# The second expert layer: 14 large experts share a step with 14 small ones, 39 steps for 46

## The chip, the cores and the metric

The kernel runs on one core of a Trainium2 chip. The metric is the device time of one execution in microseconds (us). A core has TensorE (matrix products, PE in the profile), VectorE (DVE), ScalarE (ACT), GpSimd (POOL), a queue SP that here issues most DMAs, and 16 DMA engines. A product reads weights (the stationary operand) and a moving operand and writes to PSUM banks; the number of weight columns is the number of PSUM partitions that it writes.

## The reference

Two transformer blocks on 512 tokens of width 1024. The change is in the second block's mixture of experts: every token chooses 6 of 64 experts, so 3072 assignments, 48 for an expert on average but unevenly. Each expert has gate and up weights of 1024 x 256 and down weights of 256 x 1024, in f32.

```
gate, idx = router(h)                        # 6 of 64 experts for each token
for e in experts:                            # its tokens only
    hb = silu(x[tok] @ w_gate[e]) * (x[tok] @ w_up[e])
    y[tok] += (hb @ w_down[e]) * gate[tok, e]
out = shared_expert(x) + y
```

## The kernel before

The stage is `sorted_experts_stage` (L1906 and below). The tables in `ExpertOrder` sort the experts by how many tokens chose them: four fixed experts (0 to 3) have the first four slots, whose weights can be loaded before the router is done; the others follow from most to fewest tokens. A slot is an expert's place in that order, a step the unit in which TensorE works on 128 rows (tokens).

`expert_steps` makes 46 steps of 64 slots: the 4 fixed slots and 24 more have a step of 128 rows each, and 36 share 18 steps in pairs, 64 rows each. Behind the four fixed ones, a pattern of seven steps (full, shared, full, shared, full, shared, full) is repeated six times. An expert's tokens must fit its rows: `vector` (L1460) adds 64 to the ranks of the experts with 64 rows, the largest rank is `m.most`, and if it passes 128 `overflow_stage` runs a loop over all 64 experts for the rest.

In step i TensorE's program does, in this order: turn the hidden rows of step i-1 (L1958); gate/up of step i, 8 chunks of the 1024 rows of the weights (L1970 for a full step, L1974 for a shared one, which makes two products per chunk, on columns 0 to 63 and 64 to 127 of the array, with the weights of two experts as moving operands); turn the gathered token rows of step i+1 (L1987); the list of tokens of step i+3 (L1996, L2001); down of step i-1, 2 halves of 2 chunks (L2015 full, L2020 shared). An f32 product appears as two records on PE and two weight loads on PEld. In a row, `128*64` means 128 partitions of weights by 64 columns, `128x512` the moving operand.

DVE makes the list's one-hot rows (L2058, L2062) a step ahead, the indices (L2049 to L2052), the hidden rows (L2035) and copies; ACT does the rest of the copies; POOL gathers token rows (L2119) and adds results to the output table in DRAM (L2278). Of a shared step the second expert's rows go to a second table, whose sums SP reads back (L2146) after the last shared step. SP issues the loads slot by slot in one queue: gate and up of slot n+2 (L1534) once the gate/up product of slot n-4 is done, then down of slot n (L1538) once the down product of slot n-4 is done. There are 6 buffers for gate/up and 4 for down.

Products elsewhere on which the prediction rests: L479 and L480, and L2372 and L2374, are pairs of one-column products (128 x 1 and 12 x 1 weights). In the first block's recurrence, `outputs(c)` (L552, L563) multiplies tiles of 64 by 64 and writes the PSUM partitions 0 to 63 for even chunks c and 64 to 127 for odd ones; behind it for c = 1 to 4 comes the pair L479, L480 on partition 0. L909 are attention products.

Of the kernel before, what the change touches and what calls it, by code (L numbers as in the profile page):

```python
# [4 lines left out]


# [11 lines left out]
ALU = mybir.AluOpType  # L18
# [3 lines left out]
P = 128  # L22
S = 512
T = S // P
D = 1024
KC = D // P
# [4 lines left out]
NO_TOKEN = 4096  # L31
# [3 lines left out]
FH = 2  # L35
# [1362 lines left out]

STATIC, FULL, SHARED = 4, 24, 18
FIXED = float(2 ** 20)  # L1400


def expert_steps():

    full = [(STATIC + n,) for n in range(FULL)]
    first = STATIC + FULL
    shared = [(first + 2 * n, first + 2 * n + 1) for n in range(SHARED)]
    steps = [(n,) for n in range(STATIC)]
    for n in range(6):
        a, b = full[4 * n:4 * n + 4], shared[3 * n:3 * n + 3]  # L1410
        steps += [a[0], b[0], a[1], b[1], a[2], b[2], a[3]]
    return steps


class ExpertOrder:


    def __init__(self, K, m):
        s = K.sem
        self.K, self.m = K, m  # L1420
        made, made_mm = s("order_tables_made"), s("order_products_made")
        self.beats_ready, self.slots_ready, self.rank_ready, self.ids_ready, self.turned_copied = ((made, n) for n in range(1, 6))
        self.place_mm, self.ids_mm, self.turn_mm, self.slot_mm = ((made_mm, n) for n in range(1, 5))
        self.made, self.made_mm = made, made_mm
        f = K.heads
        self.key_base, self.key, self.beats, self.light, self.count = (f[:, 5120 + 64 * n:5184 + 64 * n] for n in range(5))
        self.junk, self.slots, self.turned = f[:, 5440:5568], f[:, 5568:5696], f[:, 5696:6208]
        self.own, self.beaten, self.slot, self.last, self.number = (f[:, 6208 + n:6209 + n] for n in range(5))
        self.places = K.small[:, 768:896]
        self.scatter_base = K.small[:, 896:897]  # L1430
        self.ids = K.small[0:1, 900:964].bitcast(I32)
        flat = K.keep.rearrange("p t s -> p (t s)")
        self.both = flat[:, 512:1024].rearrange("p (t n) -> p t n", t=T)
        m.rank, m.gate = self.both[:, :, 0:64], self.both[:, :, 64:128]
        self.rank = m.chosen

    def constants(self, dve, step):
        K = self.K
# [4 lines left out]
        step(dve.tensor_scalar(self.last, self.number, 64.0, 64.0, ALU.is_ge, ALU.mult))  # L1443
        step(dve.tensor_scalar(self.scatter_base, self.last, float(S // 64), float(NO_TOKEN), ALU.mult, ALU.add))
# [62 lines left out]
class SortedWeights:  # L1507
# [32 lines left out]
    steps = expert_steps()  # L1540
    slots = [slot for step in steps for slot in step]
    step_of = [i for i, step in enumerate(steps) for _ in step]

# [52 lines left out]
HALF = P // 2  # L1596
# [311 lines left out]
def sorted_experts_stage(K, m, weights):  # L1908
# [5 lines left out]
    s = K.sem  # L1914
    f = K.heads
    order = weights.order
# [8 lines left out]
    b_list, b_xt, b_au, b_ht, b_y = K.bank[0], K.bank[1:3], K.bank[3:5], K.bank[5], K.bank[6:8]  # L1925
    rows = (slice(0, HALF), slice(HALF, P))

# [7 lines left out]
    lower = K.big[:, 8192:12288].rearrange("p (t d) -> p t d", t=T)  # L1935
    last_shared = max(i for i, step in enumerate(steps_of) if len(step) == 2)
    first_n = [weights.step_of.index(i) for i in range(N)]
    steps = range(-4, N + 1)
    has = lambda i, d: 0 <= i + d < N

    def gate_up_places(i):
        return [(n % weights.GATE_UP, 32 * (n // weights.GATE_UP + 1))
                for n in range(first_n[i], first_n[i] + len(steps_of[i]))]

    def down_places(i):
        return [(n % weights.DOWN, 16 * (n // weights.DOWN + 1)) for n in range(first_n[i], first_n[i] + len(steps_of[i]))]

    with nc.Block(no_gpsimd_drain=True) as block:
        @block.tensor
        def _(pe):  # L1950
            for i in steps:
# [8 lines left out]
                if has(i, 0):  # L1960
# [7 lines left out]
                    for c in range(KC):  # L1968
                        if len(places) == 1:
                            mm = pe.matmul(b_au[b][:, :], xt[:, b, P * c:P * c + P], gu[places[0][0]][:, :, c, :], start=c == 0,  # L1970
                                           stop=c == KC - 1)
                        else:
# [16 lines left out]
                if has(i, 3):  # L1989
                    b, slots = (i + 3) % 2, steps_of[i + 3]  # L1990
                    pe.wait_ge(listed, i + 4)
                    if i >= -2:
                        pe.wait_ge(idx_ready, 3 * i + 9)
                    for t in range(T):
                        if len(slots) == 1:
                            mm = pe.matmul(b_list[:, 0:5], onehot[:, b, t, :], m.parts[:, t, slots[0], 0:5], start=t == 0,  # L1996
                                           stop=t == T - 1)
                    if len(slots) == 2:
                        for n, part in enumerate(rows):
                            for t in range(T):  # L2000
                                mm = pe.matmul(b_list[part, 0:5], onehot[:, b, t, part], m.parts[:, t, slots[n], 0:5],  # L2001
                                               start=t == 0, stop=t == T - 1)
                    mm.then_inc(list_mm, 1)
                if has(i, -1):
# [7 lines left out]
                    for half in range(2):  # L2012
                        for j in range(FH):
                            if len(places) == 1:
                                mm = pe.matmul(b_y[half][:, :], hidt[:, b, P * j:P * j + P],  # L2015
                                               dn[places[0][0]][:, j, 512 * half:512 * half + 512], start=j == 0,
                                               stop=j == FH - 1)
                            else:
                                for n, part in enumerate(rows):
                                    mm = pe.matmul(b_y[half][part, :], hidt[:, b, P * j + HALF * n:P * j + HALF * n + HALF],  # L2020
                                                   dn[places[n][0]][:, j, 512 * half:512 * half + 512], start=j == 0,
                                                   stop=j == FH - 1)
                    mm.then_inc(y_mm, 1)

        @block.vector
        def _(dve):
            step = K.dve.on(dve)
            for i in steps:
# [14 lines left out]
                if has(i, 3):  # L2043
                    if i >= 3:
                        dve.wait_ge(scattered, 16 * (i - 2))
                    q = (i + 3) % 6
                    base = order.scatter_base if len(steps_of[i + 3]) == 2 else float(NO_TOKEN)
                    dve.wait_ge(list_mm, i + 4)
# [4 lines left out]
                if has(i, 4):  # L2053
                    b, slots = i % 2, steps_of[i + 4]
                    if i >= -2:
                        dve.wait_ge(list_mm, i + 3)
                    if len(slots) == 1:
                        dve.tensor_tensor(onehot[:, b, :, :], order.places.unsqueeze(1).broadcast_to([P, T, P]),  # L2058
                                          order.rank[:, :, slots[0]:slots[0] + 1].broadcast_to([P, T, P]),
                                          ALU.is_equal).then_inc(listed, 1)  # L2060
                    else:
                        dve.tensor_tensor(onehot[:, b, :, :].rearrange("p t (n s) -> p t n s", n=2),  # L2062
                                          order.places[:, HALF:P].unsqueeze(1).unsqueeze(1).broadcast_to([P, T, 2, HALF]),
                                          order.rank[:, :, slots[0]:slots[0] + 2].unsqueeze(3).broadcast_to([P, T, 2, HALF]),
                                          ALU.is_equal).then_inc(listed, 1)
# [1075 lines left out]
def second_experts(K):  # L3141
    m, I = K.m2, K.I
    sorted_experts_stage(K, m, K.moe2)
    overflow_stage(K, "moe2", m, I["w_exp_gate_2"], I["w_exp_up_2"], I["w_exp_down_2"], first=P, place=1, largest=S + HALF,
                   acc=K.acc2_dram)
# [73 lines left out]
```

## Time and profile before

| | |
|---|---|
| median of 3 runs | 1922.39 us (1920.13 to 1923.73) |
| profiled execution | 1921.57 us, its span 1919.8 us |
| busy | PE 1711.6 us (89%), DVE 649.2, ACT 470.4, POOL 497.1 |
| mean granted clock of TensorE | 0.938 of full speed |
| expert stage, first to last gate/up product | 1259.41 to 1859.49 us |

Times in rows are us from the start of the span. Busy time of an engine is the union of its records; the ends of matmuls are modelled, so spacings are read from starts.

### The profile page before, as it was taken

Reading aid. Unit: us, or ns where it says so; the run is one execution under the profiler, and the core shown is the slowest. Engines: PE = TensorE matmul, PEld = TensorE weight load, DVE = VectorE, ACT = ScalarE, POOL = GpSimd, SP = SyncE. Lnnn points to the kernel's source line nnn. Section 1 sums busy time; section 2 is a strip of 40 time slices with the busy share of each in tenths; the row PEclk is TensorE's granted clock in tenths of the full one; section 3 lists DMA queues with packets and bytes.
Section 4 is the critical chain, followed back from the end, with each engine's and each line's share of the span. In section 5 each row is a group of like instructions: output and inputs, shape, how many; then the busy total and the mean of one; then the engine's idle time right before and its main releaser. Section 6 shows DMA issues by size and latency. Waiting matters only on the chain. (4 is left out here: it accounts for less than half of the span.)

```text
span 1919.8 us, 20836 instructions
## 1 busy us (share of the span) xinstructions
PE 1711.6 (89%) x7286; PEld 956.4 (50%) x7286; DVE 649.2 (34%) x1621; ACT 470.4 (25%) x1012; POOL 497.1 (26%) x399
## 2 busy tenths in 40 slices
PE   6989999899999968999999969979998998999990
PEld 3434446763333326677778756444443443444440
DVE  1775416441111116651644234512212121212115
ACT  2412217321111105652742222111111111111111
POOL 4997807001111106740200000012211111121110
PEclk9799999989999988999999989989999999999995
DMA  5353410558999943512212264459999999999953
GB/s 197 132 186 110 164 56 5 220 178 343 405 406 404 400 140 137 177 65 88 94 45 88 90 247 191 174 191 323 380 385 383 371 363 357 391 349 382 335 208 137
DMA packets 114355, 446.16 MB, mean 232 GB/s; under 512 B 22372, under 2 KB 28916, under 8 KB 76872
## 3 DMA queue, kind: packets, MB, share of 16 engines
q1 hardware_dynamic: 96360, 411.13, 55.2%
q0 software_dynamic: 17856, 33.61, 7.0%
q8 instruction: 62, 1.02, 0.2%
q14 instruction: 45, 0.37, 0.1%
q10 hardware_dynamic: 32, 0.04, 0.0%
HBM read 431.00 MB, written 47.77 MB: 249 GB/s over the span
## 5 line engine op out<-in xcount | busy, mean ns | idle before, releaser
L2278 POOL DMA_INDIRECT acc_scratch<-heads,small x62 | 98.4, 1586 | 268.2 <-DVE heads L2071 148.9
L459 PE MATMUL bank<-big,h_cols 128*128 128x512 f32 x320 | 143.2, 602 | 0.3 <-ACT heads L609 0.3
L1974 PE MATMUL bank<-big,heads 128*64 128x512 f32 x384 | 132.5, 614 | 4.8 <-DMA h_cols<-in_w_exp_up_dram 2.4
L2035 DVE SCALAR_TENSOR_TENSOR heads<-heads,small,bank 128x256 f32<-128x256 f32 x46 | 22.1, 480 | 339.1 <-ACT heads L2091 339.1
L1970 PE MATMUL bank<-big,heads 128*128 128x512 f32 x304 | 135.6, 599 | 1.0 <-issue 1.0
L2119 POOL DMA_INDIRECT heads<-h_scratch,small x46 | 47.7, 1036 | 331.6 <-DVE small L2052 322.8
L1174 PE MATMUL bank<-causal,ident 128*128 128x512 f32 x178 | 92.8, 671 | 15.9 <-PEq L177 15.9
L817 POOL TENSOR_SCALAR junk_and_spare<-junk_and_spare,cond 128x512 f32<-128x512 f32 x56 | 97.5, 1741 | 5.5
L459 PEld LDWEIGHTS bank<-big,h_cols 128*128 128x128 f32 x320 | 59.9, 192 | 76.6 <-issue 76.1
L2091 ACT ACTIVATE heads<-bank 128x256 f32<-128x256 f32 x46 | 17.7, 384 | 314.5 <-PE bank L1970 179.8
L1970 PEld LDWEIGHTS bank<-big,heads 128*128 128x128 f32 x304 | 57.1, 193 | 65.9 <-issue 65.9
L1113 PE MATMUL bank<-big_parts,x_res_parts 128*128 128x512 f32 x224 | 88.6, 396 | 0.0
L1652 PE MATMUL bank<-big,heads 128*64 128x512 f32 x352 | 82.5, 623 | 5.9 <-DMA big<-in_w_exp_up_dram 5.1
L2020 PE MATMUL bank<-h_rows,heads 128*64 128x512 f32 x144 | 66.7, 703 | 16.4 <-issue 16.4
L2071 DVE COPY heads<-bank 128x512 f32<-128x512 f32 x46 | 31.8, 692 | 144.7 <-PE bank L2020 85.0
L2103 ACT ACTIVATE heads<-bank 128x512 f32<-128x512 f32 x46 | 27.5, 597 | 208.6 <-PE bank L2020 99.7
L2108 POOL MEMSET heads<- 128x2048 f32 x1 | 1.8, 1804 | 284.4 <-POOLq L1194 284.4
L820 POOL TENSOR_TENSOR h_rows<-h_rows,junk_and_spare 128x512 f32<-128x512 f32 x56 | 74.2, 1325 | 4.7
L1174 PEld LDWEIGHTS bank<-causal,ident 128*128 128x128 f32 x178 | 36.0, 213 | 67.9 <-issue 67.9
L1703 DVE SCALAR_TENSOR_TENSOR heads<-heads,small,bank 128x256 f32<-128x256 f32 x16 | 7.7, 480 | 176.4 <-ACT heads L1748 176.4
L1987 PEld LDWEIGHTS bank<-ident,heads 128*128 128x128 f32 x368 | 47.2, 192 | 37.3 <-issue 27.6
L1112 PE MATMUL bank<-big_parts,x_res_parts 128*128 128x512 f32 x160 | 63.4, 396 | 2.0 <-DVE big_parts L1097 2.0
(487 smaller groups left out, 3545.4 us busy)
## 6 DMA issues: line engine op xcount, KB each, us to landing
big<-in_w_exp_gate_dram SPq DMA_DIRECT2D x65, 1024.0 KB, 14.3
big<-in_w_exp_up_dram SPq DMA_DIRECT2D x65, 1024.0 KB, 29.1
h_rows<-in_w_exp_down_dram SPq DMA_DIRECT2D x40, 1024.0 KB, 25.7
big<-in_w_in_dram SPq DMA_DIRECT2D x13, 2048.0 KB, 9.2
junk_and_spare<-in_w_mod_dram SPq DMA_DIRECT2D x24, 1024.0 KB, 5.2
big<-in_w_exp_down_dram SPq DMA_DIRECT2D x24, 1024.0 KB, 24.7
junk_and_spare<-in_w_exp_gate_dram SPq DMA_DIRECT2D x16, 1024.0 KB, 16.6
junk_and_spare<-in_w_exp_up_dram SPq DMA_DIRECT2D x16, 1024.0 KB, 30.6
```

Of the source, the lines that this page charges most:

```text
L459: mm = pe.matmul(out, lhsT, rhs, start=c == 0, stop=c == len(lhs_rhs) - 1)
L817: ins = pool.tensor_scalar(acc if first else w[:, c, :], w[:, c, :], cond, None, ALU.mult)
L820: ins = pool.tensor_tensor(acc, acc, w[:, c, :], ALU.add)
L1112: pe.matmul(banks[t][:, :], a_high, high, start=c == 0, stop=False)
L1113: pe.matmul(banks[t][:, :], a_high, low, start=False, stop=False)
L1174: pe.matmul(bank[:, :], K.ident[:, :], K.causal[:, :], start=True, stop=True)
L1652: mm = pe.matmul(b_au[b][part, :], xt[:, b, P * c + HALF * n:P * c + HALF * n + HALF], gu[places[n]][:, :, c, :], start=c == 0, stop=c == ...
L1970: mm = pe.matmul(b_au[b][:, :], xt[:, b, P * c:P * c + P], gu[places[0][0]][:, :, c, :], start=c == 0, stop=c == KC - 1)
L1974: mm = pe.matmul(b_au[b][part, :], xt[:, b, P * c + HALF * n:P * c + HALF * n + HALF], gu[places[n][0]][:, :, c, :], start=c == 0, stop=c ...
L2020: mm = pe.matmul(b_y[half][part, :], hidt[:, b, P * j + HALF * n:P * j + HALF * n + HALF], dn[places[n][0]][:, j, 512 * half:512 * half + ...
L2119: pool.indirect_dma_start(out=xg[:, b, :], out_offset=None, in_=K.h_dram, in_offset=bass.IndirectOffsetOnAxis(idx[:, q:q + 1], 0), bounds_ ...
L2278: return pool.indirect_dma_start(out=acc, out_offset=bass.IndirectOffsetOnAxis(at, 0), in_=rows, in_offset=None, bounds_check=acc.shape[0] ...
```

## The change

There are now three kinds of shared rows. Of the 60 sorted slots the first 10 have 128 rows, the next 14 (large) 96, the next 22 (middle) 64, the last 14 (small) 32. A mixed step holds a large and a small expert, an even step two middle ones. 4 + 10 + 14 + 11 = 39 steps; behind the four fixed ones a pattern of seven (two shared, a full, three shared, a full) is repeated five times, in which mixed and even steps alternate until the even ones are used up. 96 rows are made of a column tile of 64 and one of 32, so each chunk of a mixed step has products on 64, 32 and 32 columns.

```diff
-STATIC, FULL, SHARED = 4, 24, 18
+STATIC, FULL, LARGE, MIDDLE = 4, 10, 14, 22
+ROWS = {WHOLE: [slice(0, P)], MIXED: [slice(0, 3 * QUARTER), slice(3 * QUARTER, P)], EVEN: [slice(0, P // 2), slice(P // 2, P)]}
 def expert_steps():
-    full = [(STATIC + n,) for n in range(FULL)]
-    first = STATIC + FULL
-    shared = [(first + 2 * n, first + 2 * n + 1) for n in range(SHARED)]
-    steps = [(n,) for n in range(STATIC)]
-    for n in range(6):
-        a, b = full[4 * n:4 * n + 4], shared[3 * n:3 * n + 3]
-        steps += [a[0], b[0], a[1], b[1], a[2], b[2], a[3]]
+    full = [((STATIC + n,), WHOLE) for n in range(FULL)]
+    large = STATIC + FULL
+    middle, small = large + LARGE, large + LARGE + MIDDLE
+    mixed = [((large + n, small + n), MIXED) for n in range(LARGE)]
+    even = [((middle + n, middle + MIDDLE - 1 - n), EVEN) for n in range(MIDDLE // 2)]
+    shared = [step for n in range(LARGE) for step in mixed[n:n + 1] + even[n:n + 1]]
+    steps = [((n,), WHOLE) for n in range(STATIC)]
+    for n in range(FULL // 2):
+        a, b = full[2 * n:2 * n + 2], shared[5 * n:5 * n + 5]
+        steps += [b[0], b[1], a[0], b[2], b[3], b[4], a[1]]
     return steps
+def row_tiles(part):
+    if part.stop - part.start == 3 * QUARTER:
+        return [slice(0, P // 2), slice(P // 2, 3 * QUARTER)]
+    return [part]
...
-        step(dve.tensor_scalar(self.light, K.bank[0][:, 0:64], float(STATIC + FULL), 64.0, ALU.is_ge, ALU.mult))
+        place = K.bank[0][:, 0:64]
+        step(dve.tensor_scalar(self.light, place, float(STATIC + FULL), None, ALU.is_ge))
+        for first in (STATIC + FULL + LARGE, STATIC + FULL + LARGE + MIDDLE):
+            step(dve.scalar_tensor_tensor(out=self.light, in0=place, scalar=float(first), in1=self.light, op0=ALU.is_ge, op1=ALU.add))
+        step(dve.tensor_scalar(self.light, self.light, float(QUARTER), None, ALU.mult))
...
+    def tiles(i):
+        return [(n, tile) for n, part in enumerate(ROWS[steps_of[i][1]]) for tile in row_tiles(part)]
...
                     for c in range(KC):
-                        if len(places) == 1:
...
-                            for n, part in enumerate(rows):
-                                mm = pe.matmul(b_au[b][part, :], xt[:, b, P * c + HALF * n:P * c + HALF * n + HALF],
-                                               gu[places[n][0]][:, :, c, :], start=c == 0, stop=c == KC - 1)
+                        for n, tile in tiles(i):
+                            mm = pe.matmul(b_au[b][tile, :], xt[:, b, P * c + tile.start:P * c + tile.stop],
+                                           gu[places[n][0]][:, :, c, :], start=c == 0, stop=c == KC - 1)
...
-                        dve.tensor_tensor(onehot[:, b, :, :].rearrange("p t (n s) -> p t n s", n=2),
...
+                    for slot, part in zip(steps_of[i + 4][0], ROWS[steps_of[i + 4][1]]):
+                        held = part.stop - part.start
+                        dve.tensor_tensor(onehot[:, b, :, part], order.places[:, P - held:P].unsqueeze(1).broadcast_to([P, T, held]),
+                                          order.rank[:, :, slot:slot + 1].broadcast_to([P, T, held]),
                                           ALU.is_equal).then_inc(listed, 1)
```

The list and the down product go through `tiles(i)` in the same way. The constants of the tables get a second base for the rows that go to the second table (from row 96 in a mixed step), which is two small DVE instructions more. The overflow loop's largest count becomes 608.

## Rows read from the trace of the kernel before

**Rows 1.** The page's second part: busy tenths of TensorE and DMA in 40 slices.
```profile
PE   6989999899999968999999969979998998999990
...
DMA  5353410558999943512212264459999999999953
```

**Rows 2.** Windows: start:end, length, busy us and records of each engine, clock, DMA share, GB/s.
```profile
1256.60:1300.00 43.40, 42.40 (x138) 21.88 (x139) 9.34 (x25) 5.67 (x12) 7.23 (x6) 0.93 0.53 183
1300.00:1849.00 549.00, 505.59 (x2025) 230.53 (x2025) 113.86 (x282) 75.98 (x164) 106.62 (x81) 0.96 0.96 364
1372.00:1384.00 12.00, 12.00 (x45) 6.13 (x45) 2.85 (x7) 1.82 (x5) 2.63 (x2) 1.00 1.02 388
```

**Rows 3.** Timeline of a shared and a full step: start us, length us, engine, line.
```profile
1502.03 7.09 PE L1974 MATMUL bank<-big,heads 128*64 128x512 f32 x32
...
1511.24 0.68 DVE L2062 TENSOR_TENSOR heads<-small,keep_mask 128x512 bf16<-128x512 f32 x1
...
1513.89 7.03 PE L1970 MATMUL bank<-junk_and_spare,heads 128*128 128x512 f32 x16
...
1520.76 1.05 PE L1987 MATMUL bank<-ident,heads 128*128 128x128 f32 x8
...
1521.74 0.30 PE L2001 MATMUL bank<-keep_mask,heads 128*64 128x5 bf16 x8
```

**Rows 4.** Timeline, TensorE alone: gate/up products of steps 0, 4 and 45.
```profile
1259.41 1.19 PE L1970 MATMUL bank<-big,heads 128*128 128x512 f32 x1 [0.74 <-issue]
...
1305.14 1.02 PE L1970 MATMUL bank<-big,heads 128*128 128x512 f32 x2
...
1859.49 7.03 PE L1970 MATMUL bank<-junk_and_spare,heads 128*128 128x512 f32 x16
```

**Rows 5.** The page's sixth part, DMA issues: count, KB, median us to landing.
```profile
big<-in_w_exp_up_dram SPq DMA_DIRECT2D x65, 1024.0 KB, 29.1
```

**Rows 6.** Waits, 1256 to 1878: engine, line, releaser, total us, times, longest.
```profile
POOL heads L2119 <- DVE small L2052: 322.8, 44, 11.8
...
SPq L1538 <- PE bank L2020: 175.2, 17, 13.2
```

**Rows 7.** Timeline of a shared step's down product: two experts' tiles of 64 columns.
```profile
1523.77 0.61 PE L2020 MATMUL bank<-heads 128*64 128x512 f32 x1 [1.73 <-issue]
1523.78 0.64 PE L2020 MATMUL bank<-h_rows,heads 128*64 128x512 f32 x1
1524.22 0.59 PE L2020 MATMUL bank<-heads 128*64 128x512 f32 x1
```

**Rows 8.** Timeline, TensorE, in the second block's attention: three tile sizes in a row.
```profile
792.22 1.02 PE L2372 MATMUL bank<-keep_mask,ones 128*1 128x512 f32 x2
793.17 1.01 PE L2374 MATMUL bank<-shift,ident 12*1 12x512 f32 x2
794.11 1.77 PE L909 MATMUL bank<-heads 96*128 96x384 f32 x4
```

**Rows 9.** Timeline, weight loads, from tiles of 64 columns to the whole array.
```profile
1508.09 0.14 PEld L1974 LDWEIGHTS bank<-big,heads 128*64 128x64 f32 x2 [0.29 <-issue]
1509.04 0.63 PEld L1987 LDWEIGHTS bank<-ident,heads 128*128 128x128 f32 x5 [0.81 <-issue]
```

**Rows 10.** Timeline, TensorE, behind chunks 1 and 2 of the first block's recurrence.
```profile
179.72 0.65 PE L563 MATMUL bank<-shift,heads 64*64 64x128 f32 x5
180.29 0.59 PE L479 MATMUL bank<-h_rows,ones 128*1 128x512 f32 x1
...
198.00 0.65 PE L563 MATMUL bank<-shift,heads 64*64 64x128 f32 x7
198.58 0.59 PE L479 MATMUL bank<-h_rows,ones 128*1 128x512 f32 x1
```

**Rows 11.** Timeline, DVE, in the order tables.
```profile
1222.74 0.22 DVE L1460 TENSOR_SCALAR heads<-bank 128x64 f32<-128x64 f32 x1
...
1224.85 0.21 DVE L1465 CAST small<-bank 1x64 int32<-1x64 f32 x1 [0.97 <-PE bank L1487]
```

More of the change, by code:

```diff
@@ L1443, in constants @@
         step(dve.tensor_scalar(self.last, self.number, 64.0, 64.0, ALU.is_ge, ALU.mult))
-        step(dve.tensor_scalar(self.scatter_base, self.last, float(S // 64), float(NO_TOKEN), ALU.mult, ALU.add))
+        step(dve.tensor_scalar(self.scatter_base[EVEN], self.last, float(S // 64), float(NO_TOKEN), ALU.mult, ALU.add))
+        step(dve.tensor_scalar(self.own, self.number, float(3 * QUARTER), float(S), ALU.is_ge, ALU.mult))
+        step(dve.tensor_scalar(self.scatter_base[MIXED], self.own, float(NO_TOKEN), None, ALU.add))
         step(dve.tensor_scalar(self.last, self.last, 63.0, None, ALU.add))
@@ L1540 @@
     steps = expert_steps()
-    slots = [slot for step in steps for slot in step]
-    step_of = [i for i, step in enumerate(steps) for _ in step]
+    slots = [slot for taken, _ in steps for slot in taken]
+    step_of = [i for i, (taken, _) in enumerate(steps) for _ in taken]
     def first_downs(self, sp):
@@ L1935, in sorted_experts_stage @@
     lower = K.big[:, 8192:12288].rearrange("p (t d) -> p t d", t=T)
-    last_shared = max(i for i, step in enumerate(steps_of) if len(step) == 2)
+    last_shared = max(i for i, (slots, _) in enumerate(steps_of) if len(slots) == 2)
     first_n = [weights.step_of.index(i) for i in range(N)]
@@ L1939, in sorted_experts_stage @@
     has = lambda i, d: 0 <= i + d < N
+    listed_at = list(itertools.accumulate(len(slots) for slots, _ in steps_of))
+    def tiles(i):
+        return [(n, tile) for n, part in enumerate(ROWS[steps_of[i][1]]) for tile in row_tiles(part)]
     def gate_up_places(i):
         return [(n % weights.GATE_UP, 32 * (n // weights.GATE_UP + 1))
-                for n in range(first_n[i], first_n[i] + len(steps_of[i]))]
+                for n in range(first_n[i], first_n[i] + len(steps_of[i][0]))]
     def down_places(i):
-        return [(n % weights.DOWN, 16 * (n // weights.DOWN + 1)) for n in range(first_n[i], first_n[i] + len(steps_of[i]))]
+        return [(n % weights.DOWN, 16 * (n // weights.DOWN + 1)) for n in range(first_n[i], first_n[i] + len(steps_of[i][0]))]
     with nc.Block(no_gpsimd_drain=True) as block:
@@ L1989, in _ @@
                 if has(i, 3):
-                    b, slots = (i + 3) % 2, steps_of[i + 3]
-                    pe.wait_ge(listed, i + 4)
+                    b, slots = (i + 3) % 2, steps_of[i + 3][0]
+                    pe.wait_ge(listed, listed_at[i + 3])
                     if i >= -2:
                         pe.wait_ge(idx_ready, 3 * i + 9)
[L1994 to L2002, printed above, removed]
+                    for n, tile in tiles(i + 3):
+                        for t in range(T):
+                            mm = pe.matmul(b_list[tile, 0:5], onehot[:, b, t, tile], m.parts[:, t, slots[n], 0:5],
+                                           start=t == 0, stop=t == T - 1)
                     mm.then_inc(list_mm, 1)
@@ L2013, in _ @@
                         for j in range(FH):
-                            if len(places) == 1:
-                                mm = pe.matmul(b_y[half][:, :], hidt[:, b, P * j:P * j + P],
-                                               dn[places[0][0]][:, j, 512 * half:512 * half + 512], start=j == 0,
+                            for n, tile in tiles(i - 1):
+                                mm = pe.matmul(b_y[half][tile, :], hidt[:, b, P * j + tile.start:P * j + tile.stop],
+                                               dn[places[n][0]][:, j, 512 * half:512 * half + 512], start=j == 0,
                                                stop=j == FH - 1)
[L2018 to L2022, printed above, removed]
                     mm.then_inc(y_mm, 1)
@@ L2046, in _ @@
                     q = (i + 3) % 6
-                    base = order.scatter_base if len(steps_of[i + 3]) == 2 else float(NO_TOKEN)
+                    base = order.scatter_base.get(steps_of[i + 3][1], float(NO_TOKEN))
                     dve.wait_ge(list_mm, i + 4)
@@ L3143, in second_experts @@
     sorted_experts_stage(K, m, K.moe2)
-    overflow_stage(K, "moe2", m, I["w_exp_gate_2"], I["w_exp_up_2"], I["w_exp_down_2"], first=P, place=1, largest=S + HALF,
+    overflow_stage(K, "moe2", m, I["w_exp_gate_2"], I["w_exp_up_2"], I["w_exp_down_2"], first=P, place=1, largest=S + 3 * QUARTER,
                    acc=K.acc2_dram)
```

18 lines of the change are left out of this document (5 added, 13 removed).

## The prediction

> **What bounds the kernel now.** I read the page first: busy shares (TensorE 89%) and the slices of the span [rows 1]. From the 27th slice on the DMA digit is 9 beside TensorE's 8 and 9. The change touches only the second block's experts, so I read that stage by windows [rows 2]: from 1256.6 to 1300 us the DMA engines are half used (0.53), from 1300 to 1849 us their share is 0.96 at 364 GB/s, while TensorE is busy for 505.6 of 549 us. Two limits lie close together here, and which one is meant to give way decides everything.
>
> The stage has 46 steps. Their pace without a wait is read between the starts of two gate/up products: 1502.03 for a shared step to 1513.89 for a full one is 11.86 us [rows 3]; the others without a wait lie between 11.6 and 12.1, so I use 11.9. A shared step costs no more than a full one. The first gate/up product starts at 1259.41, the last at 1859.49 [rows 4]: 600.1 us for 45 intervals. 45 x 11.9 = 535.5, so 64.6 us of the stage are waits. The SP queue's waits and the long landings (29.1 us for a 1 MB load that at 364 GB/s takes 2.9) show what for: weights, 3 MB for each of 64 experts [rows 5, 6]. After the last gate/up start 60.3 us remain to the end of the span.
>
> So TensorE's sum is 535.5 us and the weights' stream makes it 600.1. The change takes steps away, not bytes: it can only gain in the 64.6 us if the stream gets better fed, and it must not make TensorE's sum longer than the stream.
>
> **Removed.** 46 steps become 39, so 38 intervals for 45: 7 x 11.9 = 83.3 us of TensorE's sum. With them go 7 gathers and 7 scatters on POOL, which is itself the waiting one (322.8 us for DVE, [rows 6]). The rows gathered and scattered in total stay the same (3072 assignments), and so do the loads.
>
> **Added: column tiles of three sizes in one step.** In 14 mixed steps each of the 8 chunks of gate/up and each of the 4 products of down is now a product on columns 0 to 63 and two on 32 columns each. An f32 product is two records at 0.43 us spacing: 16 records of the full step take from 1513.89 to 1520.76, 0.86 us a chunk [rows 3]. Two tiles of 64 cost the same 0.86, because they run beside one another: their starts lie 0.01 us apart, and the next pair of records comes 0.45 us later (0.43 in the five behind it) [rows 7]. The question is whether a tile of 64 and tiles of 32 do so too.
>
> The trace has no tile of 32 next to one of 64, but it has changes of size. L2372 uses one column (tile 128 rows x 32 columns), L2374 one column over 12 rows (32 x 32), L909 behind it the whole array. Each is a pair of records, and the next pair starts 0.95 and 0.94 us later, not 0.86 [rows 8]. The weight load, otherwise issued ahead of the running product every 0.43 us, waits too: from 64 columns to 128, L1987's load starts 0.95 us after the last of L1974 [rows 9]. These pairs overlap in the array, so they would have to wait anyway. One place doesn't. L563 in chunk 1 of the first block's recurrence writes partitions 64 to 127, that is columns 64 to 127; L479 behind it uses column 0. If disjoint columns of different sizes ran beside one another, L479 would start with L563's last products. It starts 0.57 us after the shown start of L563, and in chunks 2 and 4, where L563 is on columns 0 to 63 and overlaps, 0.58 us (chunk 4 like chunk 2) [rows 10]. In all three, L563's last matmul (0.27 long) starts 0.38 us into its row, streams for about 0.11 and is followed 0.08 us later. Disjoint or not makes no difference there; the change of size does. L479 has a wait of its own on a sum made earlier, but the gap before it is put down to issue, not to a releaser. One transition of that kind is thin evidence, and it goes from tiles of 64 rows by 64 columns to 128 by 32, but it is the only one and it points one way.
>
> By this a chunk of a mixed step is: the 64-column pair of records 0.86, a change 0.085, the two 32-column tiles beside one another 0.86, a change back 0.085: 1.89 us instead of 0.86. (8 + 4) x 1.03 = 12.4 us more in each mixed step; 14 x 12.4 = 173.6. The list product gets four records more (8 take 0.30 us, [rows 3]) and one change more: 0.15 + 0.085, 14 times is 3.3.
>
> Bounds of a chunk: below, 0.86 (everything beside one another). Above, by a change that waits for the modelled end of a matmul, 0.59 instead of 0.43 after its start: 0.165 more a change, 2.22 a chunk, 55 us more over 168 chunks. Further above, the two 32-column tiles one behind the other too: another 0.86 a chunk, 144 us; against that stands that equal tiles of 64 do run together [rows 7]. I take 1.89, the value of the transitions that the trace shows.
>
> The Trainium skill, "TensorEngine Tiling (Array Packing)", section Tiling Modes, says that changing the tiling mode, not merely the tile, drains TensorE. By that rule no chunk of a mixed step overlaps 64 and 32 columns, which is the 1.89 side; without it the sum would be the 0.86 side.
>
> **Waits that remain.** The mixed step has 11.9 + 12.4 + 0.2 = 24.5 us for the same two experts that a shared step must feed in 11.9, so the stream catches up there. A group of 7 steps held 10 experts and took (1859.49 - 1305.14) / 41 x 7 = 94.6 us (1305.14 is the start of step 4, [rows 4]): 9.46 us an expert, gaps included. The new group holds 12: 113.5 us of stream. TensorE's side is 83.3 plus 12.6 for each mixed step: 108.5 with two (two of the groups), 121 with three, 133.7 with four. Waits of 5 us twice, 10 in all; six buffers ahead carry some surplus over from the groups with three. I take 7, with 0 (the stream at the 388 GB/s of the 12 us window in [rows 2]) and 25 (latencies at every even step) as ends.
>
> **At nothing.** The one-hot rows become two DVE instructions instead of one (0.68 us, [rows 3]); DVE is busy 114 of the 549 us [rows 2], and the list is wanted one step later. If that cover were gone it would be 0.2 us a step. The order tables get two scalar instructions and three of the kind of L1460 (0.22): the 0.97 us in which DVE waits for the ids product takes them in; uncovered it is under 1 us, once [rows 11]. SP issues the same 3 loads an expert; a mixed step releases two buffers at once, like a shared one. The last two-expert step is again the last but one, so the final reads follow it as before; its longer down product is in the 173.6.
>
> **Sum.** -83.3 + 173.6 + 3.3 = +93.6 for TensorE; waits 64.6 go and 7 come: -57.6. Together +36.0. The profiled execution took 1921.57 us (span 1919.8 and 1.8 around it), 0.8 below the median 1922.39. 1921.6 + 36.0 = 1957.6, say **1958 us**.
>
> **Rivals.**
> 1. Tiles of different size do run beside one another (the other side of this forecast: faster). Place: the twelve chunks of a mixed step; decided at once by whether L479's case is general. For it: the 64-column pairs show that products on different columns run together, and nothing but one transition shows that size matters. Then TensorE's sum is 452 us and the stream bounds the whole stage: 12 experts a group at 9.46 us give 567 us for what took 568, no gain; at a DMA share of 1.02, which a 12 us window in the middle shows, for 0.96 it is 549 x 0.06 = 33 us less. I take half, 15: 1907 us.
> 2. A change of size costs more than 0.085, up to the wait for the modelled end: 55 us more, less the 7 of waits: 2006 us; halfway 1982. For it: the load that starts 0.5 us late [rows 9]. Against: the spacing of 0.94 and 0.95 in the two switches of [rows 8].
> 3. Changes cost nothing but the tiles still don't overlap: a chunk is 1.72, 168 x 0.17 = 29 us less, with waits of 20 in place of 7: 1942 us.
> 4. The 32-column tiles don't run together: 144 on top, 2095 us.
> 5. It doesn't do what it says: if an expert has more rows than its slot, the fallback loop over 64 experts runs and costs far over a thousand us. The reference's router for these inputs gives, behind the four fixed experts, 98 to 75 rows for the ten full slots, 74 to 58 for the large (room 96), 56 to 23 for the middle (64), 22 to 2 for the small (32). It fits everywhere.
>
> **How the numbers follow.** Forecast 0.60 (1946 to 1972 by the ends of the waits); rival 1: 0.17; rival 2: 0.12; rival 3: 0.08; rival 4 and anything above 2000: 0.03. The range leaves out rival 1 and the far end: **1938 to 2000**. A measurement of this kernel tells about 0.2% (4 us) from no change. Faster by more: 0.14 (rival 1 without its zero end); within: 0.04; slower: 0.82.
>
> **What would show it.** Right: the gate/up products of a mixed step take about 15 us, with 64-column and 32-column records in alternation, never starting together; the DMA share of the stage falls clearly below 0.96; TensorE hardly waits for weights. Wrong: 64- and 32-column records start within 0.05 us of one another and a mixed step takes 12 us (rival 1, then waits for the weights of both tables grow past 100 us); or alternation with gaps well over 0.1 us (rival 2).

## The result and the profile after

The changed kernel takes 1975.07 us (median of 4 runs, 1973.15 to 1976.34), the kernel before 1921.56 (4 runs, 1920.13 to 1923.73). The ratio is 1.0279, with an interval of 1.0266 to 1.0293: 53.5 us slower. The forecast was 1958 with 1938 to 2000. The profiled execution took 1973.15 us (span 1971.1), and the differences below are between spans, 51.3 us.

The page's second part, as [rows 1]: busy tenths of TensorE and DMA in 40 slices of the now longer span.

```profile
PE   6999999989999959999999699799999999999990
...
DMA  5353410668999854223023444578899999999723
```

From the 27th slice on TensorE is at 9 without a break. The windows say the same, as [rows 2]: start:end, length, busy us and records of PE, PEld, DVE, ACT and POOL, granted clock, DMA share, GB/s.

```profile
1300.00:1900.00 600.00, 600.00 (x2368) 186.26 (x2367) 98.07 (x259) 64.36 (x139) 88.20 (x67) 1.00 0.88 333
1372.00:1384.00 12.00, 12.00 (x59) 4.84 (x57) 2.90 (x10) 1.85 (x4) 2.62 (x2) 1.00 1.01 383
```

TensorE is busy in all 600 us at a granted clock of 1.00, and the DMA share fell from 0.96 to 0.88. The stage had two limits close together; now it has one, TensorE (kernel 7 below tests that). The second row is a reminder to read a stage and not a moment: 12 us in its middle still show a share of 1.01.

The timeline of TensorE, as [rows 4] and in place of the shared step of [rows 3]: start us, length us, engine, line, stationary tile, moving tile, records. It shows the first gate/up product of the stage, two chunks of the first mixed step with the start of a third, and the last gate/up product.

```profile
1257.39 5.13 PE L1993 MATMUL bank<-big,heads 128*128 128x512 f32 x6 [0.75 <-issue]
...
1304.15 1.62 PE L1993 MATMUL bank<-big,heads 128*64 128x512 f32 x3
1305.16 0.62 PE L1993 MATMUL bank<-h_cols,heads 128*32 128x512 f32 x1
1305.61 0.59 PE L1993 MATMUL bank<-big,heads 128*32 128x512 f32 x1
1305.62 0.59 PE L1993 MATMUL bank<-h_cols,heads 128*32 128x512 f32 x1
1306.14 1.62 PE L1993 MATMUL bank<-big,heads 128*64 128x512 f32 x3
1307.15 0.62 PE L1993 MATMUL bank<-h_cols,heads 128*32 128x512 f32 x1
1307.60 0.59 PE L1993 MATMUL bank<-big,heads 128*32 128x512 f32 x1
1307.60 0.59 PE L1993 MATMUL bank<-h_cols,heads 128*32 128x512 f32 x1
1308.12 0.64 PE L1993 MATMUL bank<-big,heads 128*64 128x512 f32 x1
...
1899.44 7.03 PE L1993 MATMUL bank<-junk_and_spare,heads 128*128 128x512 f32 x16
```

Read it by starts. The row at 1304.15 holds three records: the two of the 64-column tile and, merged with them because the operands have one name, the first of the large expert's 32-column tile. The small expert's 32-column product (from h_cols) starts at 1305.16, and so does the large one's. Those two tiles run side by side: 1305.61 and 1305.62. But they start 1.01 us after the 64-column tile, and the next chunk comes 0.98 us after them. A chunk is 1306.14 - 1304.15 = 1.99 us, the next 1.98, where two tiles of 64 took 0.86 [rows 3, 7].

The weight loads of the same chunk, as [rows 9]; in brackets the idle time of the weight loading before them.

```profile
1305.16 0.11 PEld L1993 LDWEIGHTS bank<-big,heads 128*32 128x32 f32 x1 [0.81 <-issue]
...
1306.14 0.19 PEld L1993 LDWEIGHTS bank<-big,heads 128*64 128x64 f32 x2 [0.84 <-issue]
```

Between loads of the same size there are 0.29 us of idling [rows 9]; in front of a load of another size there are 0.81 and 0.84 us, and that load starts together with its product (1305.16 and 1306.14 in both tables). That happens twice in every chunk. A product of the other size starts 1.01 - 0.43 = 0.58 us after the start of the last record before it on the way to 32 columns, and 0.98 - 0.43 = 0.55 us on the way back; the modelled length of a record is 0.59.

The waits of the stage, 1256 to 1930 us, as [rows 6]: engine, line, releaser, total us, times, longest.

```profile
DVE heads L2044 <- ACT heads L2096: 400.9, 39, 16.0
ACT heads L2096 <- PE bank L1993: 380.6, 39, 15.4
POOL heads L2124 <- DVE small L2061: 375.6, 37, 16.2
PEld bank L1993 <- issue: 266.5, 562, 0.8
```

Every other engine waits for TensorE or for one that does. No row names a DMA as TensorE's releaser in this stretch. The page's median landing of an up load, 29.1 us before [rows 5], is 19.3 now.

From the first gate/up product to the last it is 642.05 us for 38 intervals, 600.1 for 45 before. The tail behind it grew too. Four rows of the timeline of before and four of after: the scatter of the last two-expert step, SP's read of the lower sum, DVE's last addition to it, and SP's read for the output. First before:

```profile
1871.71 1.55 POOL L2278 DMA_INDIRECT acc_scratch<-heads,small  x1 [9.14 <-DVE heads L2071]
...
1875.74 1.76 SPq L2146 DMA_DIRECT2D big<-acc_scratch  x4
...
1894.38 1.23 DVE L2075 TENSOR_TENSOR x_res<-x_res,big 128x1024 f32<-128x1024 f32 x1
1897.75 2.80 SPq L3180 DMA_DIRECT2D h_rows<-acc_scratch  x4
```

and after:

```profile
1916.02 1.55 POOL L2283 DMA_INDIRECT acc_scratch<-heads,small  x1 [13.69 <-DVE heads L2076]
...
1922.10 1.76 SPq L2151 DMA_DIRECT2D big<-acc_scratch  x4
...
1941.50 1.23 DVE L2080 TENSOR_TENSOR x_res<-x_res,big 128x1024 f32<-128x1024 f32 x1
...
1948.00 2.53 SPq L3185 DMA_DIRECT2D h_rows<-acc_scratch  x4
```

The last gate/up start stands 60.35 us ahead of the span's end before, and 71.66 after. 4.4 of these 11.3 us are the mixed step's longer down product. From scatter to read it is 6.1 us for 4.0, from that read to DVE's first work on it 10.6 for 9.8, from the end of DVE's last addition to the final read 5.3 for 2.1, and from there to the end of the span 23.1 for 22.1.

The third of these has a releaser, in the waits of the SP queue from 1860 us on: TensorE's sequencer, at the start of the overflow stage's block (L2184, now L2189). Before and after:

```profile
SPq L2184 <- PEq L2184: 0.7, 1, 0.7
SPq L2189 <- PEq L2189: 3.8, 1, 3.8
```

**The ledger** of +51.3: seven steps less, -83.3 (45 - 38 intervals at 11.9); mixed steps, 642.05 - 38 x 11.9 = 189.9 in the intervals and 4.4 in the tail, +194.2, or 13.9 for each of 14; the 64.6 us by which the stage before exceeded its pace gone, -64.6; the rest of the tail, +6.9; a stage that began at 1257.39 and not 1259.41, -2.0 (that start lies between 1249.5 and 1261.2 in the profiled executions of these kernels). The 64.6 us were not all waits: from 1259.41 to 1859.49 TensorE was busy for 556.4 us and idle for 43.7, and the 20.9 us by which 556.4 exceeds 535.5 go with a granted clock of 0.96. Both parts are gone in the changed kernel.

### The profile page after: what moved, and what is told of

The parts are those of the page before. It is cut to its first block and busy times, and to the rows that moved or that the text cites. A ratio compares the mean times of both kernels' runs of the same rounds, so it can differ in the third digit from the quotient of the medians.

```text
span 1971.1 us, 21279 instructions
## 1 busy us (share of the span) xinstructions
PE 1799.2 (91%) x7608; PEld 906.1 (46%) x7608; DVE 634.1 (32%) x1602; ACT 458.0 (23%) x984; POOL 478.6 (24%) x385
## 5 line engine op out<-in xcount | busy, mean ns | idle before, releaser
L1993 PE MATMUL bank<-big,heads 128*64 128x512 f32 (+2 forms) x816 | 314.4, 605 | 1.0 <-issue 1.0
L2283 POOL DMA_INDIRECT acc_scratch<-heads,small x55 | 87.2, 1585 | 282.2 <-DVE heads L2076 180.9
L1993 PEld LDWEIGHTS bank<-big,heads 128*64 128x64 f32 (+2 forms) x816 | 76.2, 135 | 158.0 <-issue 156.2
L2044 DVE SCALAR_TENSOR_TENSOR heads<-heads,small,bank 128x256 f32<-128x256 f32 x39 | 18.7, 480 | 400.9 <-ACT heads L2096 400.9
L2029 PE MATMUL bank<-h_rows,heads 128*64 128x512 f32 (+2 forms) x296 | 123.7, 604 | 0.6 <-ACT heads L2090 0.6
L1993 PE MATMUL bank<-junk_and_spare,heads 128*64 128x512 f32 (+1 forms) x224 | 104.2, 601 | 0.0
L1993 PE MATMUL bank<-h_cols,heads 128*64 128x512 f32 (+1 forms) x208 | 101.2, 605 | 0.0
L1114 PE MATMUL bank<-big_parts,x_res_parts 128*128 128x512 f32 x224 | 88.4, 395 | 0.0
L1671 PE MATMUL bank<-big,heads 128*64 128x512 f32 x352 | 82.1, 621 | 6.4 <-DMA big<-in_w_exp_up_dram 5.8
L2029 PE MATMUL bank<-heads 128*64 128x512 f32 (+2 forms) x176 | 86.1, 606 | 0.0
L2029 PE MATMUL bank<-big,heads 128*64 128x512 f32 (+2 forms) x152 | 73.2, 605 | 0.0
## 6 DMA issues: line engine op xcount, KB each, us to landing
big<-in_w_exp_up_dram SPq DMA_DIRECT2D x65, 1024.0 KB, 19.3
```

The source lines that it names most:

```text
L1114: pe.matmul(banks[t][:, :], a_high, low, start=False, stop=False)
L1993: mm = pe.matmul(b_au[b][tile, :], xt[:, b, P * c + tile.start:P * c + tile.stop], gu[places[n][0]][:, :, c, :], start=c == 0, stop=c == K ...
L2029: mm = pe.matmul(b_y[half][tile, :], hidt[:, b, P * j + tile.start:P * j + tile.stop], dn[places[n][0]][:, j, 512 * half:512 * half + 512] ...
L2283: return pool.indirect_dma_start(out=acc, out_offset=bass.IndirectOffsetOnAxis(at, 0), in_=rows, in_offset=None, bounds_check=acc.shape[0] ...
```

## Experiments

The theory: column tiles of different size don't run beside one another though their columns are apart, and every change of size costs something on top; equal tiles do run together. Its rivals: a third tile in a chunk is what costs, whatever its size; tiles of 32 columns are slow in themselves; the weights' stream or the longer lists set the time. Kernels 1 to 4 ran together beside the kernel before (1920.8 us, median of 19), kernels 5 to 8 beside it again (1919.58, median of 19).

### 1. Four tiles of 32 columns in the mixed step

```diff
 def row_tiles(part):
     if part.stop - part.start == 3 * QUARTER:
-        return [slice(0, P // 2), slice(P // 2, 3 * QUARTER)]
+        return [slice(QUARTER * n, QUARTER * n + QUARTER) for n in range(3)]
```

> The changed kernel with one edit: the 96 rows of a large expert are three tiles of 32 columns, so a mixed step has four tiles of 32 and no change of size within a chunk. Theory A (a change of size ends the overlap): the four run beside one another, a chunk takes 0.86 us, a mixed step 12 us, TensorE's sum is 39 steps x 11.9 and the weights' stream bounds the stage again: 1890 to 1915 us in all. Rival B (more products in a chunk, whatever their size, cost the time): four products for three, a mixed step over 26 us, 1990 us or more. Rival C (four tiles of 32 run two by two): a chunk of 1.7 us, 1960 us.

Measured: 1917.27 us (10 runs, 1911.19 to 1922.67), ratio 0.998 (0.9964 to 0.9996). More products than in the changed kernel, and 57.8 us less. Timeline of TensorE in the first mixed step:

```profile
1301.30 0.63 PE L1993 MATMUL bank<-big,heads 128*32 128x512 f32 x3
1301.32 0.62 PE L1993 MATMUL bank<-h_cols,heads 128*32 128x512 f32 x1
1301.75 0.60 PE L1993 MATMUL bank<-big,heads 128*32 128x512 f32 x3
1301.77 0.59 PE L1993 MATMUL bank<-h_cols,heads 128*32 128x512 f32 x1
...
1308.30 1.16 PE L2006 MATMUL bank<-ident,heads 128*128 128x128 f32 x8
```

Three records of the large expert and one of the small start within 0.02 us, and the next four 0.43 to 0.45 us later. A gate/up product takes 7.0 us, that of a full step. So neither the number of tiles nor the width of 32 costs anything: the mixture of sizes did.

And yet the stage is hardly shorter than in the kernel before: the first gate/up start is at 1255.47 and the last at 1848.47, 593.0 us where 38 steps of 11.9 are 452. The windows (columns as above) and the wait row tell why:

```profile
1300.00:1835.00 535.00, 436.20 (x2631) 179.60 (x2633) 94.18 (x249) 62.04 (x134) 87.84 (x67) 0.90 0.96 367
```

```profile
PE bank L1993 <- DMA big<-in_w_exp_up_dram: 84.4, 18, 9.0
```

The DMA share is 0.96 at 367 GB/s, the figures of [rows 2]. TensorE is idle for 98.8 us of this stretch, mostly before up weights land, and its granted clock fell to 0.90. One such place on TensorE's timeline, and its windows before and after the clock rose:

```profile
1817.42 1.08 PE L1993 MATMUL bank<-h_cols,heads 128*32 128x512 f32 x3 [6.02 <-DMA big<-in_w_exp_up_dram]
1817.44 1.06 PE L1993 MATMUL bank<-big,heads 128*32 128x512 f32 x1
...
1821.66 0.69 PE L1993 MATMUL bank<-h_cols,heads 128*32 128x512 f32 x3
```

```profile
1817.40:1821.60 4.20, 4.18 (x20) 1.14 (x24) 0.00 (x0) 0.00 (x0) 0.00 (x0) 0.50 1.03 353
1822.00:1824.40 2.40, 2.40 (x28) 0.77 (x24) 0.00 (x0) 0.00 (x0) 0.00 (x0) 1.00 1.01 411
```

Behind 6.02 us of idling TensorE is granted 0.50, its level of 1.2 GHz, in the window of 4.2 us, and 1.00 in the next one. In these 535 us about 535 / 593 x 38 = 34.3 steps pass, 408 us at 11.9; the 28 us by which the busy time of 436 exceeds that fit such starts. Time freed on TensorE, which is not the bound here, came back as idling and as a lower clock.

### 2. The mixed step's products grouped by size

All products on 64 columns first, then all on 32: four changes of size in a step and not 24.

```diff
+    def by_size(i, chunks):
+        if steps_of[i][1] != MIXED:
+            return [(c, n, tile) for c in chunks for n, tile in tiles(i)]
+        return [(c, n, tile) for wide in (True, False) for c in chunks for n, tile in tiles(i)
+                if (tile.stop - tile.start == P // 2) == wide]
...
-                    for c in range(KC):
-                        for n, tile in tiles(i):
+                    for c, n, tile in by_size(i, range(KC)):
...
```

The down product goes through `by_size` too.

> The changed kernel with the products of a mixed step in another order: all 64-column products first, then all 32-column ones, so 4 changes of size for 24. Theory A: the two sizes still don't overlap, a chunk costs 0.86 + 0.86, and only 20 changes of 0.13 us go from each of 14 mixed steps: 2.7 x 14 = 37 us less than the changed kernel, about 1938 us. Rival B (the number of products): no change, 1975. Rival D (the changes themselves are all of the cost, different sizes could overlap otherwise): a mixed step of 13 us, under 1915.

Measured: 1944.93 us (4 runs, 1942.99 to 1947.94), ratio 1.0117 (1.0092 to 1.0142): 30 us less than the changed kernel. TensorE in the first mixed step:

```profile
1303.93 7.63 PE L1998 MATMUL bank<-big,heads 128*64 128x512 f32 x17
1310.95 0.62 PE L1998 MATMUL bank<-h_cols,heads 128*32 128x512 f32 x1
...
1317.94 1.16 PE L2011 MATMUL bank<-ident,heads 128*128 128x128 f32 x8
```

7.02 us for eight chunks of 64 columns, 6.99 for those of 32: 1.75 a chunk, twice the 0.86 and little more. This parts the price in two: lost overlap, 0.86 a chunk, stays; the changes, 0.27 less 0.03, go. Over a mixed, an even and a full step it is 47.36 us for 50.04; 14 x 2.68 = 37.5 less. Only 30 show, 7 us short of the 1938 expected. That fits the stream coming near again: TensorE now waits 10.5 us for up weights, where it had not waited.

### 3. The mixed step on two tiles of 64

```diff
+    def halves(i):
+        return list(enumerate(ROWS[EVEN])) if steps_of[i][1] == MIXED else tiles(i)
...
-                        for n, tile in tiles(i):
+                        for n, tile in halves(i):
...
```

The down product goes through `halves` too.

> The changed kernel with the gate/up and down products of the mixed steps on two tiles of 64 columns, as in the even steps. This changes what is computed: rows 64 to 95 of a mixed step get the small expert's weights. Lists, gathers, scatters and loads stay. Theory A: what 39 steps would give without sizes, the stream as the bound, 1890 to 1915 us and within 4 us of the run with four tiles of 32. Rival E (the new order of slots feeds the stream worse, whatever TensorE costs): 1940 us or more.

Measured: 1915.54 us (10 runs, 1911.93 to 1920.73), ratio 0.9967 (0.9952 to 0.9981). The window of the stage:

```profile
1300.00:1835.00 535.00, 436.12 (x1970) 185.84 (x1969) 94.89 (x252) 61.99 (x134) 86.63 (x66) 0.91 0.96 366
```

A quarter fewer records than in kernel 1 (1970 for 2631), and the same busy time to 0.1 us. Four tiles of 32 are as good as two of 64, and the lists, the gathers and the scatters of the new packing, all kept here, cost nothing that shows.

### 4. The kernel before, with mixed sizes put in

In its 18 shared steps the second expert's 64 columns become two tiles of 32. Order, lists, steps and loads stay.

```diff
-                            for n, part in enumerate(rows):
-                                mm = pe.matmul(b_au[b][part, :], xt[:, b, P * c + HALF * n:P * c + HALF * n + HALF],
+                            for n, part in ((0, slice(0, 64)), (1, slice(64, 96)), (1, slice(96, P))):
+                                mm = pe.matmul(b_au[b][part, :], xt[:, b, P * c + part.start:P * c + part.stop],
...
```

The down product has the same edit.

> The kernel before (46 steps, same order, same rows) with one edit: in the gate/up and down products of its 18 shared steps the second expert's 64 columns are two tiles of 32. Same results. Theory A: 12 chunks x 1.13 us = 13.6 us more in each of 18 steps, 244 us, less the 64.6 us of waits for weights: about 2101 us. Rival E (it is the order of slots and the count of steps that costs): unchanged, 1922 us. Rival B (a third product of half the columns costs its own 0.86 us without any change of size): 18 x 12 x 0.86 = 186, less 64.6, 2043 us.

Measured: 2095.34 us (4 runs, 2094.44 to 2099.01), ratio 1.0901 (1.0875 to 1.0928). Timeline of TensorE, and the window of the stage:

```profile
1318.80 1.07 PE L1974 MATMUL bank<-h_cols,heads 128*64 128x512 f32 x2
1319.81 1.05 PE L1974 MATMUL bank<-big,heads 128*32 128x512 f32 x4
1320.79 1.07 PE L1974 MATMUL bank<-h_cols,heads 128*64 128x512 f32 x2
```

```profile
1300.00:2000.00 700.00, 700.00 (x2399) 230.18 (x2398) 112.04 (x279) 74.40 (x161) 105.13 (x80) 1.00 0.79 285
```

The same 1.01 and 0.98 us in another kernel. The stage is 768.2 us, which less 45 x 11.9 leaves 232.7, or 12.9 for each of 18 steps; twelve chunks at 1.985 for 0.86 are 13.5. The mechanism alone, without the packing, makes the loss, and it is shown.

### 5. Kernel 1 with the loads in the order in which buffers come free

Kernel 1 waits for weights at a DMA share of 0.96. Is the order of SP's loads at fault, or are there just too many bytes?

```diff
-            for n in range(4, total):
-                if n + 2 < total:
-                    sp.wait_ge(au_mm, weights.step_of[n - 4] + 1)
-                    weights.gate_up(sp, n + 2)
-                sp.wait_ge(y_mm, weights.step_of[n - 4] + 1)
-                weights.down(sp, n)
+            loads = [(weights.step_of[n - 6], 0, n) for n in range(6, total)]
+            loads += [(weights.step_of[n - 4] + 1, 1, n) for n in range(4, total)]
+            for _, is_down, n in sorted(loads):
...
```

> The run with four tiles of 32, with one more edit: SP issues the loads in the order in which buffers come free (a gate/up load is no longer behind a down load whose buffer comes free later). Theory A with the stream as the bound, and part of the bound made by the queue's own waits: the DMA share from 1300 to 1835 us rises from 0.96 towards 1.0, up to 20 us less, 1897 to 1912 us. Rival F (the bound is the bytes alone): 1917, no change. Rival G (gate/up loads in front delay the down loads that TensorE needs first): slower than 1917 by 5 us or more.

Measured: 1918.64 us (11 runs, 1911.4 to 1921.39), ratio 0.9986 (0.9974 to 0.9998), no gain over kernel 1. The window:

```profile
1300.00:1835.00 535.00, 442.15 (x2627) 177.37 (x2629) 95.64 (x255) 62.11 (x134) 86.62 (x66) 0.90 0.97 365
```

Share and rate are what they were. The order only moved TensorE's waits: the 84.4 us for up weights are gone, and the idle time of 92.9 us now stands in front of the down product, whose down weights are loaded later in this order. Kernel 1 had 12.1 us there. The row is from the waits of the stage:

```profile
PE bank L2029 <- issue: 92.9, 23, 8.4
```

### 6. Kernel 1 with fewer bytes

From slot 4 on, half of each expert's down weights is loaded: 2.5 MB for 3.

```diff
-        sp.dma_start(self.dn[q], self.w_down[at].rearrange("e (p j) d -> (e p) j d", p=P)).then_inc(self.d_in[q], 16)
+        part = slice(0, 2 if n < 4 else 1)
+        sp.dma_start(self.dn[q][:, part, :], self.w_down[at].rearrange("e (p j) d -> (e p) j d", p=P)[:, part, :]).then_inc(self.d_in[q], 16)
```

> The run with four tiles of 32, with the down weights of slots 4 to 63 loaded by half (one of the two chunks; the other is left as it was, so the result is not the reference's): 2.5 MB an expert for 3. If the stream bounds the 39 steps of equal tiles, the stage shortens with the bytes, 593 x (1 - 0.13) = 515 us, and the whole to about 1840 us. If TensorE's or another engine's work bounded it, it stays at 1917.

Measured: 1858.24 us (4 runs, 1852.92 to 1858.51), ratio 0.9668 (0.965 to 0.9686). The stage is 531.1 us for 593.0. Window and wait:

```profile
1300.00:1780.00 480.00, 427.42 (x2668) 177.83 (x2671) 95.74 (x255) 62.02 (x135) 88.19 (x67) 0.95 0.94 351
```

```profile
PE bank L1994 <- DMA big<-in_w_exp_up_dram: 44.1, 16, 5.4
```

One sixth fewer bytes for each expert from slot 4 on, 10% less stage. The bytes bound kernel 1. They still bound this one in part (share 0.94, 44.1 us of waits). The 515 us expected took the stage to shrink in full proportion to the bytes; it took 16 us more, at a share and a rate a little under kernel 1's (0.94 for 0.96, 351 for 367 GB/s), and why is not shown.

### 7. The changed kernel with the same fewer bytes

The edit is that of kernel 6, on the changed kernel.

> The changed kernel (tiles of 64, 32, 32) with the same half loads of down weights. Theory A: TensorE bounds it in every step and nothing waits for weights, so it stays within 4 us of the changed kernel, 1971 to 1979 us. If the stream had a part in its time, it falls by 20 us or more.

Measured: 1971.24 us (4 runs, 1964.84 to 1974.02), ratio 1.027 (1.0253 to 1.0287). The window:

```profile
1300.00:1880.00 580.00, 580.00 (x2297) 180.20 (x2297) 93.47 (x248) 61.12 (x132) 87.16 (x66) 1.00 0.80 288
```

The share falls from 0.88 to 0.80, and the stage stays (641.6 us from first to last gate/up start for 642.05). What took 62 us from kernel 1 takes nothing here: the changed kernel's stage is bound by TensorE alone.

### 8. The kernel before with the order of kernel 5

The edit is that of kernel 5, on the kernel before.

> The kernel before (46 steps) with only the order of SP's loads changed to the order in which buffers come free. If the queue's own waits make part of the 64.6 us of waits for weights: 1905 to 1916 us. If only bytes count: 1921. If the order alone gives what the run with both edits gives, the 39 steps with equal tiles bring nothing of their own.

Measured: 1927.88 us (8 runs, 1923.06 to 1930.9), ratio 1.0039 (1.0026 to 1.0053): slower, against the 1905 to 1916 expected. The window:

```profile
1300.00:1849.00 549.00, 489.07 (x2000) 221.61 (x1998) 113.22 (x281) 75.06 (x162) 105.00 (x80) 0.95 0.95 360
```

The share is 0.95 for 0.96, the rate 360 for 364 GB/s. The hope that some of the 4% of idle DMA time hangs on the order of loads was wrong. As in kernel 5 the order moved TensorE's waits: the 11.5 us for up weights of the kernel before are gone, and in front of the down product there are 60.1 us for 31.7.

```profile
PE bank L2020 <- issue: 60.1, 8, 12.9
```

TensorE's idle time in the stage grew from 43.7 to 60.3 us and the stage from 600.1 to 607.5. That the down weights now come too late fits, but the view names no releaser for these waits, so it is argued.

## Why the prediction was right, point by point

**What bounds the kernel before: right, with one reading that was not.** The 64.6 us were called waits; 43.7 of them are idle time of TensorE and 20.9 are slower products, as the ledger says. Of the idle time 11.5 us stand to up weights by name and 31.7 in front of the down product. (The DMA digit is 9 from the 28th slice on and not from the 27th [rows 1].) Two limits lie close together. Kernel 1 shows it best: it takes over 80 us of steps from TensorE and gains 3.5 us (0.2%), since the stream needs its time.

**Seven steps less, 83.3 us: right.** With equal tiles all 39 steps keep the old pace (kernel 1: 7.0 us for a gate/up product).

**Different sizes don't overlap: right, and on thin evidence.** The one transition at L563 and L479 [rows 10] was general. Kernel 4 shows it without the packing, kernel 1 takes it away by changing one slice list. The Trainium skill, "TensorEngine Tiling (Array Packing)", section Tiling Modes, says that changing the mode drains TensorE. The trace agrees: the weight loading is idle for 0.81 to 0.84 us at each change, and for 0.29 between loads of the same size [rows 9].

**The price of a change: the term that was mis-sized.** I took 0.085 us from [rows 8]. It is 1.01 - 0.86 = 0.15 from 64 columns to 32 and 0.98 - 0.86 = 0.12 back. A chunk is 1.985 us, not 1.89; over 168 chunks that is 16.0 us, nearly all of the 17.3 by which the mixed steps (194.2) exceed their forecast (173.6 + 3.3). The transitions in [rows 8] were products of one column and of 12 rows; the rows with wide stationary tiles [rows 9] would have been the nearer ones, and rival 2, which rested on them, lay half right: 1975 is above the 1946 to 1972 that the forecast itself spans, inside the range, and short of rival 2's halfway point of 1982. Its mechanism came truer than its sum. The next product does start close to the modelled end of the last (0.58 and 0.55 us after its start, for 0.59). But the recorded price put the 0.165 us of that wait on top of the 0.085, where it takes its place: a chunk is then 1.72 + 0.33 = 2.05 us and not 2.22, which makes 1978 us and not 2006.

**Waits, 7 us: too many.** None came. With 13.9 us for a mixed step in place of 12.6, TensorE needs 111 us in a group with two of them, for 113.5 of stream, and more than the stream in every other; that the buffers carried the remaining 2 us is argued. That is 7 us less.

**The tail: missed.** +6.9 us that no term held. 2.1 lie between the last two-expert scatter and SP's read of the sum. In the kernel before, that step holds two of the smallest experts, 3 and 2 rows by the router; now it is a mixed one with 58 and 2. The distance is 3.6 to 4.0 us in the three profiled kernels with the old packing (before, 4 and 8) and 5.8 to 6.1 in the seven with the new one, whatever their tiles: it is the packing. That the larger scatter lands later is the likely reason. 3.1 lie between DVE's last addition and the final read, and there TensorE's sequencer is the one that SP waits for. That wait is 0.7 to 0.8 us in the three kernels without tiles of 32 in their gate/up and down products (before, 3 and 8) and 3.7 to 4.3 us in the seven with them, whatever their packing. So the tiles of 32 bring it, by way of TensorE's program. In each of these seven a packet of queue q8, of the kind "instruction", falls into that time, and in none of the three; that TensorE is waiting for its program there was not tested. The remaining 1.8 us are 0.8 until the read reaches DVE and 1.0 behind the final read, and stay open.

So +36.0 became +51.3: +17.3 for the mixed steps, -7.0 waits, +6.9 tail, -2.0 start. The waits and the tail cancel each other, which is luck; what is left is nearly all the price of the changes.

**Rivals.** Rival 1 (sizes overlap, 1907) and rival 3 (changes cost nothing, 1942) are refuted by the 1.01 and 0.98 us; rival 4 by records at 1305.61 and 1305.62; rival 5 by the time. Rival 1's account of what follows if the steps did keep their pace, a stage held by the stream, was right: kernel 1 is that case, and it came out at 1917, nearer to its zero end than to the 1907 that I took.

**At nothing: right.** Kernel 3 keeps every added list, index and scatter and is 0.3% faster than before.

## What to carry to other kernels

Pack TensorE with column tiles of one size: a 96 + 32 split is four tiles of 32, not 64 + 32 + 32. Products on tiles of 64 and of 32 columns, f32 with 512 moving columns, did not run beside one another here, and each change of size cost 0.12 to 0.15 us more, so where sizes must mix, group them. And before freeing an engine, look at the next limit: 83 us of TensorE's steps taken away were worth 3.5 us here, because the DMA share already was 0.96. Kernel 1, which computes what the kernel before does, is faster than it by 0.2%.

## What the runs showed of the hardware that was not expected

- Four f32 products on tiles of 32 columns, three of one expert and one of another, run at four times the rate of one: four records start within 0.02 us, every 0.43 us (kernel 1). Nothing is lost against two tiles of 64 (436.20 and 436.12 us busy).
- A change between column tiles costs more than one between products of one column (0.12 to 0.15 against 0.085), and more toward the smaller tile.
- Row gathers and scatters weigh more in DMA time than in bytes. Kernel 1's stage, 1256 to 1848 us, by queue: packets, MB, share of 16 engines.

```profile
q1 hardware_dynamic: 25195, 183.48, 76.0%
q0 software_dynamic: 10512, 23.82, 15.7%
```

The second queue, that of the gathers and scatters, moves 11.5% of the bytes in 17% of the engines' busy time. Neither order of loads tried here raised the stage's share over 0.97.
